# Seven products in place of eight in the input projection of a decoder block

## What was changed

The projection is made by one level of Strassen's scheme in Winograd's form. Rows, contraction and columns are each cut into two halves. For two upper row tiles with two lower ones, contraction halves of 512, and a pair of column blocks (one in the left 1548 columns, one in the right), seven half products replace eight:

- x operands: A11, A12, S2 = S1 - A11, S3 = A11 - A21, A22, S1 = A21 + A22, S4 = A12 - S2
- w operands: B11, B21, T2 = B22 - T1, T3 = B22 - B12, T4 = T2 - B21, T1 = B12 - B11, B22

The rows are taken in four groups of four tiles (`GROUPS_X`), and for each group w_in in four pairs of column blocks of 388, 388, 386 and 386: 16 blocks `n`, each of seven products `i`. A product is 2 row tiles x 4 chunks x 3 = 24 matmuls. The operands stand above in the order of the products. T4's low part is made by VectorE (`split_lo` there), the other six by GpSimd. High and low parts of w lie in a ring of three and are made two products ahead. M1 is copied out of PSUM by ScalarE, the second product is summed onto it in the same bank, and so is the last onto the sixth, once VectorE has read that one; VectorE's `combine` makes the other quarters. The sums of x and of w are VectorE's. All is unrolled in place of loops.

Cut to its core (declarations, semaphores and the removed loops are left out, they stand in the kernel above):

```diff
-    NB = 9
-    BW = N // NB
...
+    WIDTHS = (388, 388, 386, 386)
...
+    PRODS = 7
...
+    A11, A12, S2, S3, A22, S1, S4 = range(PRODS)
+    B11, B21, T2, T3, T4, T1, B22 = range(PRODS)
+    POOL_LO = (B11, B21, T2, T3, T1, B22)
+    BANK_OF = (0, 0, 1, 2, 3, 4, 4)
+    Q11, Q12, Q21, Q22 = range(4)
...
+            def load_w(n, quarter):
+                if n >= 2:
+                    sp.wait_ge(pool_lo_done, len(POOL_LO) * (n - 1))
+                    sp.wait_ge(w_summed, 4 * (n - 1))
+                kh, right = {Q11: (0, 0), Q12: (0, 1), Q21: (1, 0), Q22: (1, 1)}[quarter]
+                at = right * NH + OFFSETS[n % CBLK]
+                sp.dma_start(raw[:, n % 2, quarter, :, 0:width(n)], w_view[kh][:, :, at:at + width(n)])\
+                    .then_inc(w_loaded[n % 2][quarter], 16)
...
+            for n in range(BLOCKS):
+                if n + 1 < BLOCKS:
+                    for quarter in (Q11, Q21, Q12, Q22):
+                        load_w(n + 1, quarter)
+                for t in range(2):
+                    sp.wait_ge(c11_copied, 2 * n + t + 1)
+                    store(n, 0, 0, t, z11[:, t, :], z11_stored[t])
+                store_c(n, 0, 1, 0)
+                store_c(n, 2, 1, 1)
+                store_c(n, 4, 0, 1)
...
+            def split_hi(n, i):
+                k = n * PRODS + i
+                if k >= RING:
+                    act.wait_ge(product, 2 * (k - RING) + 2)
+                if i in (T1, T2, T3, T4):
+                    act.wait_ge(w_summed, summed_n(n, i))
+                else:
+                    loaded(act, n, {B11: Q11, B21: Q21, B22: Q22}[i])
+                nc.scalar.copy(b_hi[:, k % RING, :, 0:width(n)], source(n, i)).then_inc(b_hi_done, 1)
...
+            for n in range(BLOCKS):
+                for i in range(PRODS):
+                    g, turn = read_at(n, i)
+                    if turn is not None:
+                        for p in range(2):
+                            high(g, turn, p)
+                    ahead_n, ahead_i = divmod(n * PRODS + i + 2, PRODS)
+                    if ahead_n < BLOCKS:
+                        split_hi(ahead_n, ahead_i)
+                    if n % CBLK == 0 and n + CBLK < BLOCKS and i == PRODS - 1:
+                        for b in range(QT):
+                            load_x(n // CBLK + 1, b)
+                    if n % CBLK == 1 and n + CBLK <= BLOCKS and 2 <= i < 2 + QT and n // CBLK + 1 < GROUPS_X:
+                        square(n // CBLK + 1, i - 2)
+                    if n == 2 * CBLK + 2 and i == 3:
+                        load_early()
+                    if i == 0:
+                        for t in range(2):
+                            act.wait_ge(product, 2 * (n * PRODS + i) + t + 1)
+                            if n >= 1:
+                                act.wait_ge(combined, 10 * (n - 1) + 9 + t)
+                            nc.scalar.copy(u2[:, t, 0:width(n)], acc[(10 * n + t) % BANKS][:, 0:width(n)])\
+                                .then_inc(m1_copied, 1)
+                    if i == 1:
+                        for t in range(2):
+                            act.wait_ge(product, 2 * (n * PRODS + i) + t + 1)
+                            if n >= 1:
+                                act.wait_ge(z11_stored[t], 16 * n)
+                            nc.scalar.copy(z11[:, t, 0:width(n)], acc[(10 * n + t) % BANKS][:, 0:width(n)])\
...
+            def split_lo(n, i):
+                k = n * PRODS + i
+                pool.wait_ge(b_hi_done, k + 1)
+                nc.gpsimd.tensor_tensor(b_lo[:, k % RING, :, 0:width(n)], source(n, i),
+                                        b_hi[:, k % RING, :, 0:width(n)].bitcast(F32),
+                                        ALU.subtract).then_inc(pool_lo_done, 1)
...
+            def x_sums(g, p):
+                upper, lower = xb[:, p, :], xb[:, 2 + p, :]
+                dve.wait_ge(normed, g * QT + 2 + p + 1)
+                nc.vector.tensor_tensor(x_sum[:, p, :], lower[:, 0:DH], lower[:, DH:], ALU.add).then_inc(x_summed, 1)
+                dve.wait_ge(x_summed, 8 * g + 2 * p + 1)
+                nc.vector.tensor_tensor(lower[:, 0:DH], upper[:, 0:DH], lower[:, 0:DH], ALU.subtract)\
+                    .then_inc(x_summed, 1)
+            def second_x_sum(g, p):
+                dve.wait_ge(x_summed, 8 * g + 2 * p + 2)
+                dve.wait_ge(turned, turn_n(g, A11, p) + 1)
+                nc.vector.tensor_tensor(xb[:, p, 0:DH], x_sum[:, p, :], xb[:, p, 0:DH], ALU.subtract)\
+                    .then_inc(x_summed, 1)
+            def fourth_x_sum(g, p):
+                dve.wait_ge(x_summed, 8 * g + 5 + p)
+                dve.wait_ge(turned, turn_n(g, A12, p) + 1)
+                nc.vector.tensor_tensor(xb[:, p, DH:], xb[:, p, DH:], xb[:, p, 0:DH], ALU.subtract)\
+                    .then_inc(x_summed, 1)
+            def low(g, i, p):
+                dve.wait_ge(a_hi_done, turn_n(g, i, p) + 1)
+                cols = slice(p * P, (p + 1) * P)
+                nc.vector.tensor_tensor(a_lo[:, i, :, cols], tp[p][:, :].rearrange("p (k c) -> p k c", c=P),
+                                        a_hi[:, i, :, cols].bitcast(F32), ALU.subtract).then_inc(a_lo_done, 1)
+            def w_sum(n, i):
+                w, q = slice(0, width(n)), raw[:, n % 2, :, :, :]
+                if i == T1:
+                    loaded(dve, n, Q11)
+                    loaded(dve, n, Q12)
+                    if n >= 1:
+                        dve.wait_ge(pool_lo_done, pool_lo_n(n - 1, T1))
+                    out, a, b = first_sum[:, :, w], q[:, Q12, :, w], q[:, Q11, :, w]
+                elif i == T2:
+                    loaded(dve, n, Q22)
+                    if n >= 1:
+                        dve.wait_ge(dve_lo_done, n)
+                    dve.wait_ge(w_summed, summed_n(n, T1))
+                    out, a, b = second_sum[:, :, w], q[:, Q22, :, w], first_sum[:, :, w]
+                elif i == T3:
+                    dve.wait_ge(w_summed, summed_n(n, T2))
+                    out, a, b = q[:, Q12, :, w], q[:, Q22, :, w], q[:, Q12, :, w]
+                else:
+                    loaded(dve, n, Q21)
+                    dve.wait_ge(pool_lo_done, pool_lo_n(n, T2))
+                    out, a, b = second_sum[:, :, w], second_sum[:, :, w], q[:, Q21, :, w]
+                nc.vector.tensor_tensor(out, a, b, ALU.subtract).then_inc(w_summed, 1)
...
+            for n in range(BLOCKS):
+                g1, c = n // CBLK + 1, n % CBLK
+                for i in range(PRODS):
+                    g, turn = read_at(n, i)
+                    if turn is not None:
+                        for p in range(2):
+                            low(g, turn, p)
+                    if i == 0:
+                        w_sum(n, T3)
+                    if i == 2:
+                        w_sum(n, T4)
+                    if i == 3:
+                        split_lo(n)
+                    if n + 1 < BLOCKS and i == 5:
+                        w_sum(n + 1, T1)
+                    if n + 1 < BLOCKS and i == 6:
+                        w_sum(n + 1, T2)
+                    if g1 < GROUPS_X:
+                        if c == 2 and i < QT:
+                            norm(g1, i)
+                        if c == 2 and i in (4, 5):
+                            x_sums(g1, i - 4)
+                        if c == 3 and i == 1:
+                            for p in range(2):
+                                second_x_sum(g1, p)
+                        if c == 3 and i == 2:
+                            for p in range(2):
+                                fourth_x_sum(g1, p)
+                    combine(n, i)
...
+            def multiply(n, i):
+                g, k = n // CBLK, n * PRODS + i
+                if i in POOL_LO:
+                    pe.wait_ge(pool_lo_done, pool_lo_n(n, i))
+                else:
+                    pe.wait_ge(dve_lo_done, n + 1)
+                for t in range(2):
+                    pe.wait_ge(a_lo_done, turn_n(g, i, t) + 1)
+                    fresh = i == 0 or BANK_OF[i] != BANK_OF[i - 1]
+                    if fresh:
+                        bank_free(n, BANK_OF[i], t)
+                    elif i == B21:
+                        pe.wait_ge(m1_copied, 2 * n + t + 1)
+                    else:
+                        pe.wait_ge(combined, 10 * n + 7 + t)
+                    bank = acc[(10 * n + 2 * BANK_OF[i] + t) % BANKS]
+                    for j in range(KH):
+                        for a, w in ((a_hi, b_hi), (a_lo, b_hi), (a_hi, b_lo)):
+                            mm = nc.tensor.matmul(bank[:, 0:width(n)], a[:, i, j, t * P:(t + 1) * P],
+                                                  w[:, k % RING, j, 0:width(n)],
+                                                  start=fresh and j == 0 and a is a_hi and w is b_hi,
+                                                  stop=j == KH - 1 and w is b_lo, skip_group_check=True)
+                    mm.then_inc(product, 1)
```

(73 more changed lines are left out.)

386 lines of the change are left out of this document (184 added, 202 removed).

## The program it belongs to

```python
IN_WIDTHS = (RET_WIDTH,) * 4 + (CONV_WIDTH,) * 3 + (NSA_WIDTH,) + (NSA_KV_WIDTH,) * 6 + (3 * NSA_HEADS,)
        h = rms_norm(x, norm_mix[l])
        z = jnp.einsum('bsd,de->bse', h, w_in[l])
        ...
        x = x + jnp.einsum('bse,ed->bsd', mixed, w_out[l])
        h = rms_norm(x, norm_mlp[l])
        x = x + jnp.einsum('bsf,fd->bsd', jnp.square(jax.nn.relu(jnp.einsum('bsd,df->bsf', h, w_up[l]))), w_down[l])
```

## The kernel as it stood

| | |
|---|---|
| median of 3 runs | 3366.46 us (3362.8 to 3375.06) |
| profiled execution | 3370.5 us |
| its span | 3368.7 us |
| TensorE busy | 3177.6 us, 94% |
| VectorE, ScalarE, GpSimd busy | 1475.2, 1028.5, 1124.9 us |
| mean granted clock of TensorE | 0.967 of full speed |

### Its profile

How to read it: one execution, slowest core, us unless ns; L and a number is a source line. 1 busy time by engine, 2 the same in 40 slices (tenths; PEclk the granted TensorE clock), 3 DMA queues, 4 the chain that set the end, 5 groups by cost and what they waited for, 6 DMA issues and landing times. The chain is left out here.

```text
span 3368.7 us, 42734 instructions
## 1 busy us (share of the span) xinstructions
PE 3177.6 (94%) x15498; PEld 2486.4 (74%) x15498; DVE 1475.2 (44%) x2725; ACT 1028.5 (31%) x1668; POOL 1124.9 (33%) x619
## 2 busy tenths in 40 slices
PE   7999999678889999999968999999999999999999
PEld 7999999554555555555547888888887888878887
DVE  3113111456566666666524333453335433354333
ACT  3012000234444444444323222232223322332221
POOL 3212210334242332231024444344443544444442
PEclk9999999678899999999988999999999999999999
DMA  5233221301010100010032333233332333223331
GB/s 177 97 112 99 99 96 48 110 28 65 33 65 33 65 33 33 33 39 7 7 126 89 108 115 112 75 121 122 125 106 75 125 125 125 87 94 119 100 100 62
DMA packets 159646, 285.71 MB, mean 85 GB/s; under 512 B 15007, under 2 KB 122271, under 8 KB 157468
## 3 DMA queue, kind: packets, MB, share of 16 engines
q1 hardware_dynamic: 151324, 271.51, 23.7%
q10 hardware_dynamic: 8192, 12.48, 1.2%
HBM read 241.81 MB, written 42.14 MB: 84 GB/s over the span
## 5 line engine op out<-in xcount | busy, mean ns | idle before, releaser
L1643 POOL TENSOR_TENSOR tail_down_lo<-tail_down_raw,tail_down_hi 128x2048 fp32r<-128x2048 f32 x80 | 368.9, 4611 | 875.3 <-ACT tail_down_hi L1690 875.3
L1790 DVE TENSOR_TENSOR tail_y<-tail_acc,tail_y 128x512 f32<-128x512 f32 x640 | 433.4, 689 | 275.7 <-PE tail_acc L1891 268.9
L1865 PE MATMUL tail_up<-tail_hT_hi,tail_up_hi 128*128 128x512 f32 x1024 | 399.9, 391 | 2.5 <-DVE tail_hT_lo L1814 2.5
L1891 PE MATMUL tail_acc<-tail_down_hi,tail_f_hi 128*128 128x512 f32 x1024 | 400.8, 391 | 0.1
L1865 PE MATMUL tail_up<-tail_hT_lo,tail_up_hi 128*128 128x512 f32 x1024 | 399.4, 390 | 0.0
L1865 PE MATMUL tail_up<-tail_hT_hi,tail_up_lo 128*128 128x512 f32 x1024 | 399.4, 390 | 0.0
L1891 PE MATMUL tail_acc<-tail_down_lo,tail_f_hi 128*128 128x512 f32 x1024 | 398.6, 389 | 0.0
L1891 PE MATMUL tail_acc<-tail_down_hi,tail_f_lo 128*128 128x512 f32 x1024 | 398.5, 389 | 0.0
L1777 DVE TENSOR_TENSOR tail_f<-tail_relu 128x512 f32<-128x512 f32 x128 | 123.9, 969 | 622.1 <-ACT tail_relu L1698 622.1
L328 PE MATMUL proj_acc<-proj_w_hi,proj_hT_hi 128*128 128x344 f32 x1152 | 370.4, 322 | 10.1 <-issue 9.5
L328 PE MATMUL proj_acc<-proj_w_hi,proj_hT_lo 128*128 128x344 f32 x1152 | 368.3, 320 | 0.0
(11 more groups left out here) (251 smaller groups left out, 5307.5 us busy)
## 6 DMA issues: line engine op xcount, KB each, us to landing
tail_up_raw<-in_w_up SPq DMA_DIRECT2D x64, 1024.0 KB, 5.3
tail_down_raw<-in_w_down SPq DMA_DIRECT2D x64, 1024.0 KB, 4.9
proj_w_raw<-in_w_in SPq DMA_DIRECT2D x18, 1376.0 KB, 6.3
z_scratch<-proj_z_out SPq DMA_DIRECT2D x144, 172.0 KB, 1.8
mix_z<-z_scratch SPq DMA_DIRECT2D x16, 1548.0 KB, 6.8
tail_down_raw<-in_w_out SPq DMA_DIRECT2D x16, 1024.0 KB, 4.9
proj_x_tile<-in_x ACTq DMA_DIRECT2D x16, 512.0 KB, 4.1
mixed_scratch<-mix_mixed SPq DMA_DIRECT2D x16, 512.0 KB, 3.0
```

The costliest lines, as they stand in the source:

```text
L1643: nc.gpsimd.tensor_tensor(dn_lo[:, b, :, :], dn_raw[:, :, :], dn_hi[:, b, :, :].bitcast(F32), ALU.subtract).then_inc(dn_lo_done, 1)
L1790: nc.vector.tensor_tensor(y[:, yb, tt, cols], acc[i % AR][:, :], y[:, yb, tt, cols], ALU.add).then_inc(added, 1)
L1865: mm = nc.tensor.matmul(up_ps[t % 2][:, :], w[:, b, k, cols], h[:, k, :], start=k == 0 and w is up_hi and h is h_hi, stop=k == KT - 1 and ...
L1891: mm = nc.tensor.matmul(acc[i % AR][:, :], a[:, first + k, tt * P:(tt + 1) * P], w[:, b, k, c * BANK:(c + 1) * BANK], start=k == 0 and a i ...
```

## A guess before measuring

TensorE was taken to bound the old projection, the port shared by GpSimd and VectorE the new: projection +24 us, clock drops +6, 3370.5 + 30 = 3400, less most of 4 us to the median, 3397 us; range 3346 to 3436.

## On the chip

Change in run time: +0.39%.

The changed kernel takes 3384.0 us (median of 12 runs, 3375.6 to 3387.0) against 3371.9 for the kernel before on the same chip (12 runs, 3362.3 to 3376.0): ratio 1.0039, 95% interval 1.0029 to 1.0050. It is slower by 12 us. That is the forecast's direction and inside its range, but under half of the forecast 30 us and, by the bound of 0.5%, within "no change". The profiled execution took 3375.6 us, the shortest of the twelve, with a span of 3373.6.

A forecast was written before the change was run, and what follows sets the result against it.

The forecast's parts named there:

- the bound of 0.5%: Whole kernel: about 0.5%, 17 us, is what a measurement can tell from no change; within it 24%, slower 64%.
- What bounds the kernel before: Projection: TensorE bounds it, with 344-column matmuls at 156.2 ns each, while GpSimd and VectorE are mostly idle.
- TensorE's gain: Projection: 2688 matmuls of mean 387 columns at 174 ns, 29.2 us a block; some 63 us gained if only TensorE counted.
- The two engines exclude each other: Each block: GpSimd's and VectorE's SBUF pieces lock one port pair, so 21.1 + 8.9 = 30.0 us against TensorE's 29.2.
- A plain block of 31.7 us: Blocks without x work: 30.0 us of port work plus 1.7 us idle in the fourth sum's chain.
- Clock drops in plain blocks, +6 us: Ten plain blocks: short waits drop TensorE's clock three times, adding 6 us.
- The third block, 49.5 us: Third block of three groups: norms and half sums delay product 5's combination; TensorE stands 12 us, slow clock costs 1.9.
- The fourth block (35.7) and block 0 (end at 66.5): Fourth blocks: 56 transposes, 5.3 us, TensorE leads, 35.7 us. Block 0: waits for S2 until 34, ends at 66.5 us.
- Sum: Projection: blocks behind block 0 total 541 us, so the last product ends at 608 us against 584, +24.
- The second rival: Port-bound, but third blocks take only their port sum of 39 us, and roots and drops cost nothing: 3353 us, 24%.
- The first rival: TensorE stays the bound, faster: sums find the port free often enough, a block costs 29.2 us, total 3297 us; 8%.
- The third: Rival: clock and waits feed each other, seven other plain blocks +13 us, third blocks +12: 3422 us, 18%.

The follow-up runs named there:

- Experiment 1: Changed kernel with GpSimd's low parts of w cut to 2 columns of each chunk, the rest constant zero: 3314.4 us, ratio to the kernel before 0.982.
- experiment 4: Changed kernel with all seven low parts of w on VectorE and none on GpSimd: 3333.4 us, ratio to the kernel before 0.987.
- Experiment 2: Changed kernel with the third block's half sums of x moved behind the combinations of products 5 and 6 on VectorE: 3367.4 us.
- experiment 6: Changed kernel, all low parts on VectorE, third block's half sums later, block 0's x sums before w sums, M1's copy before T2's high part: 3330.2 us.
- experiment 7: As experiment 6, but with B22's low part back on GpSimd: 3328.5 us, ratio to the kernel before 0.987.

## Review

### Why the prediction was right, and where it was off

- **What bounds the kernel before**: right. In its steady stretches a column block of 192 matmuls takes 30.08 us, 156.7 ns each, time after time in both traces (the 156.2 of the prediction came of counting the cut matmuls at both ends of a stretch).
- **TensorE's gain**: the count was right, the duration too small. I put 387 columns at 174 ns by a straight line between 344 and 512; they take 177.1. That is 0.5 us a block, 8 us in all, and it lay unseen inside the blocks that I had priced as bound by the port.
- **The two engines exclude each other**: right, the core of the forecast. Experiment 1 all but removes GpSimd's hold, with it the time its low parts take, and gains 70 us; experiment 4 keeps the work and halves its time on the port and gains some 50, though VectorE then has more to do. In both no sum on VectorE lasts longer than 1.78 us.
- **A plain block of 31.7 us**: the step that failed. The port's work was right (6 x 3.48 + 5 x 1.76 = 29.7 us by the minima), but the 1.7 us of idle port that I added was too much, and I walked one block with GpSimd already as late as it can be, and used that for all. In the last group its low part of T2, wanted 8.5 us after the block's start, is ready after 6.83, 7.77, 8.62 and 8.55 us in the four blocks: it enters the group with a lead, loses 0.9 us of it in each block, and only in the third has none. That block takes 30.8 us (30.9 in the second trace), so the idle port comes to some 1.1 us. There the first wait without x work shows (timeline of TensorE):

```profile
557.27 0.34 PE L531 MATMUL proj_acc<-proj_b_lo,proj_a_hi 128*128 128x386 f32 x1
557.96 0.41 PE L531 MATMUL proj_acc<-proj_b_hi,proj_a_hi 128*128 128x386 f32 x1 [0.34 <-DVE proj_z_out L431]
```

  It is 0.34 us, for a combination. Plain blocks with a lead measured 29.9, TensorE's own 29.8. All blocks but the third ones of groups 1 to 3 make 8.5 us of the 16 that the stage came out shorter. For 2.7 of them, in group 4, the lead is shown as above; for the rest, mostly in second blocks (31.7 in place of 33.8), it is argued.
- **Clock drops in plain blocks, +6 us**: none. With no waits the granted clock stays at 1.00 (columns as above). It stays there too behind the waits of 1.66 and 1.65 us for product 6 in the second blocks of groups 2 and 3 (second row: the first of them, at 240.45), where the 1.72 us of the earlier trace rows was followed by 0.50:

```profile
490.00:500.00 10.00, 10.00 (x58) 10.00 (x57) 6.13 (x6) 3.40 (x3) 9.28 (x4) 1.00 0.23 82
236.00:246.00 10.00, 8.35 (x47) 8.05 (x47) 10.00 (x5) 2.88 (x5) 9.66 (x6) 1.00 0.16 60
```

- **The third block, 49.5 us**: right in place and cause, and near in size (46.9). Product 6 waits 9.4 us in group 1, where I had 12. The clock behind it cost more than I took: 0.50 for 10.3 us (row below), and product 6 took 7.1 us in place of 4.25, so 2.8 against 1.9. (The stretch in the kernel before that I read as 3.8 us at 0.50 is 3.4, from 311.0 to 314.4, and the earlier trace rows shows 8 instructions a us at full clock, not 9.) Experiment 2 shows what stood ahead of the combination.

```profile
136.20:146.50 10.30, 6.11 (x19) 6.14 (x20) 6.71 (x7) 0.00 (x0) 0.62 (x1) 0.50 0.15 55
```

- **The fourth block (35.7) and block 0 (end at 66.5)**: 35.8 and 67.4. The long wait of block 0 for S2 was there, with its releaser (L363), 11.6 us until 34.65.
- **Sum**: 541 us behind block 0 forecast, 524.8 measured. The 2.6 us of each long third block make 8 of the difference, the others 8.5, block 0 takes 1 back. The stage was forecast 24 us longer and came out 8 longer; on the medians 30 us were forecast and 12 measured. The direction owes something to luck: the matmuls' missing 3 ns lengthen the blocks that TensorE bounds by 0.5 us each, some 4 us of those 8 (an estimate, from eight such blocks), and I had not put them there.
- **Chances**: 12 us is 0.4%, so by the bound of 0.5% the result fell where I had put 24%, not into the 64% of "slower". The second rival, port-bound with the x work fitting in (3353 us), was wrong in its mechanism, for the x work did not fit in, and farther from 3384 than the forecast's 3397. The first rival's condition, sums that find the port free, did not hold in the changed kernel; experiment 1 makes it hold and comes to 3314 us, where the rival had 3297. The third expected more low clock: the third blocks do have one or two low stretches each, the plain ones none.

### What to carry to other kernels

Fewer multiplications cost sums, and the sums must be priced on the engine and on the port they run on: two columns of busy time that each fit under TensorE's can still be one queue. Here GpSimd needs 3.5 us for what VectorE does in 1.76, and holds the shared port all that time, so leaving the low parts with it cost some 50 us; all of it on VectorE, with combinations ahead of the next group's sums, gives 3330 us against 3373 (experiment 6). Only experiment 7 comes as low, and four runs each do not tell the two apart. When a block is walked, walk two or three in a row: a lead built up in one block hides a deficit for several.

### What the runs showed of the hardware that I had not expected

- A VectorE operation that waits for the port does not always go next. In experiment 2 it sat through a whole further GpSimd piece (6.46 us for 1.76), and so it did once each in two other traces, where at 1911.16 and in the changed kernel's third block it got in between two pieces. What decides it was not tried.
- The spacing of fp32r matmuls does not follow one line in their width: 0.455 ns a column at 344, 0.456 at 388, 0.459 at 386, 0.458 at 366 and 394, but 0.441 at 512. The cause was not tried.
- The granted clock did not answer to a wait's length alone: 0.50 behind 1.72 us in the kernel before, 1.00 behind 1.66 in the changed one. What else decides it was not tried.
- The later stages, unchanged, vary by 14 us from trace to trace (2776.5 to 2790.7). That is more than the effect under study; the stage ends, which vary by 2 to 3 us, tell these versions apart better than single totals do.
